# Two-block sequence model on one core: the last output tile formed by token halves of 256 columns

## The chip, the core and the metric

The kernel runs on one core of a Trainium2 chip. TensorE (PE in the rows; PEld is its weight load), VectorE (DVE), ScalarE (ACT), GpSimd (POOL) and the DMA queue of SyncE (SP) each run their own list of instructions in order, and wait for each other through semaphores. The metric is the device time of one execution in microseconds. A comparison of two versions of this kernel can tell some 0.2% (3.8 us) from no change.

## The reference

Two transformer blocks follow each other, for 512 tokens with 1024 channels. What matters here is the very end, the gated feed-forward layer of the second block and the norm that closes the model:

```
def ffn_sublayer(h, w_ffn_in, w_ffn_down):
    gate, up = jnp.split(h @ w_ffn_in, 2, axis=-1)
    return (jax.nn.silu(gate) * up) @ w_ffn_down
...
def second_block(...):
        ...
        h = rms_norm_2(x, norm_ffn_w[i]) * (1.0 + scale) + shift
        x = x + gate * ffn_sublayer(h, w_ffn_in[i], w_ffn_down[i])
    return rms_norm_2(x, final_norm_w)
```

The norm divides each token's 1024 channels by the root of their mean square, so no channel of a token can be written out before the last channel of that token is known. It sums over channels only: one token does not need another.

## The kernel before

Activations lie transposed: 128 channels on the partitions, 512 tokens along the free dimension, and eight such tiles (`KD = 8`) make up the 1024 channels. `xT` holds the residual x. Matrix products are made in split precision: each weight unit (128 rows by 8 times 128 columns) and each activation tile is split into an upper and a lower part, and for each of the contraction tiles TensorE runs three matmuls of 512 columns, w_hi by hi, w_lo by hi and w_hi by lo, each with a weight load of its own.

The down projection `ffn_down` contracts over 22 tiles (`F_TILES`), so an output tile takes three weight units (8 + 8 + 6 contraction tiles) and 66 matmuls. There are eight output tiles, n = 0 to 7. The function `project_split` (called `project` in `pe_ffn2`) waits for each unit in turn, just before the first matmul that uses it:

```
                for u in range(-(-n // 8)):
                    ...
                    unit[0] += 1
                    pe.wait_ge(*at_count("split", unit[0] - unsplit[0]))
```

The units come from HBM through a ring of six slots. In this part of the program GpSimd splits them, in `pool_split`: it waits until the unit has landed and until the home of its upper part is free (L2689 and L2690), writes the upper part into that home (L2692, tile `hi_late` or `hi_ring`), then the lower part back into the ring slot (L2694, tile `lo_ring`), and raises `split`. There are three homes for upper parts, used in turn (`homes=3`; `hi_ffn[(u - FFN_FIRST) % 3]`), so the upper part of a unit can be written only when the unit three before it has been used up. The order on every engine is the order in which the code is written; there is no scheduler.

After each output tile, DVE adds gate times y to the residual (L2586), ACT squares the result into `hT` (L2592), and DVE adds the squares of tiles 1 to 6 onto tile 0, one tile late (`dve_add_squares`, L2598). After the last output tile TensorE sums over the partitions with a matrix of ones in two full-precision matmuls, one of the added squares and one of tile 7's (`norm_added`); ACT forms the reciprocal root as Ln and Exp (L2603, L2605, in `act_std`); DVE scales the eight tiles of x into `hT` (L2624, in `dve_norm`), and SP stores each of them, 256 KB (L3099).

Of the kernel before, what the change touches and what calls it, by code (L numbers as in the profile page):

```python
# [11 lines left out]
ALU = mybir.AluOpType  # L12
ACT = mybir.ActivationFunctionType
# [4 lines left out]
P = 128  # L18
T = 512
D = 1024  # L20
LN_EXP = "natural_log_exp_and_others"
KD = D // P
TT = T // P
RING = 6
# [21 lines left out]
F_TILES = 22  # L46
# [219 lines left out]
def two_block_program(nc, x_d, w_d, mod_w_d, c_d, col_d, con_d, sma_d, lora_d, combine_d, h_d, y_d, x_kept_d, out_d):  # L266
    with ExitStack() as ctx:
        signals = {}

        def S(name):  # L270

            while name in GOES_ON:
                name = GOES_ON[name][0]
            if name not in signals:
                signals[name] = ctx.enter_context(nc.semaphore(name))
            return signals[name]

        def at_count(name, n):

            semaphore = S(name)  # L280
            while name in GOES_ON:
                name, before = GOES_ON[name]
                n = n + before
            return semaphore, n
# [14 lines left out]
        xT = sb("xT", [P, KD, T])  # L299
# [27 lines left out]
        def column(name, i=0, rows=P):  # L327
            return col[0:rows, COL[name] + i:COL[name] + i + 1]
# [94 lines left out]
        at = {}  # L423
# [2116 lines left out]
        ffn_hi_r = halves("ffn_act_hi", "arena", 12288, F_TILES, T)  # L2540
        ffn_h_hi_r = halves("ffn_h_hi", "arena", 23552, KD, T)

        def pe_ffn2(pe, mm, take, project, project_both, norm_added):
            h_tiles = [(ffn_h_hi_r[:, k, :], hT_r[:, k, :]) for k in range(KD)]
            project_both([(("ffn_gate", 0), ("ffn_silu", 1), None), (("ffn_up", 0), ("ffn_act", 1), None)], h_tiles, "norm_ffn2_h")
            for n in range(1, F_TILES):
                project(("ffn_gate", n), ("ffn_silu", n + 1), h_tiles, None, None)
                project(("ffn_up", n), ("ffn_act", n + 1), h_tiles, None, None)
            act_tiles = [(ffn_hi_r[:, k, :], ffn_act_r[:, k, :]) for k in range(F_TILES)]
            for n in range(KD):  # L2550
                project(("ffn_down", n), ("x_ffn2", n + 1), act_tiles, "ffn_lo", list(range(1, F_TILES + 1)) if n == 0 else None)
                if n == 0:
                    out = take(("norm_out2", "sum"), ("norm_out2_std", 1))
            norm_added("norm_out2", out)

        def act_ffn2(act, steps):
            def upper(n):
# [13 lines left out]
        def dve_ffn2(dve, steps):  # L2571
            def lower(n):
                dve.wait_ge(*at_count("ffn_hi", n + 1))
                dve.tensor_tensor(ffn_act_r[:, n, :], ffn_act[:, n, :], ffn_hi_r[:, n, :].bitcast(F32), ALU.subtract).then_inc(S("ffn_lo"), 1)

            for n in range(F_TILES):
                dve.wait_ge(*at_count("ffn_silu", n + 1))
                dve.wait_ge(*at_count("unit_done", at[("unit", "ffn_up", n)]))
                dve.tensor_tensor(ffn_act[:, n, :], ffn_silu[:, n % 2, :], bank[at[("ffn_up", n)]][:, :], ALU.mult).then_inc(S("ffn_act"), 1)  # L2579
                if n:  # L2580
                    lower(n - 1)
            lower(F_TILES - 1)
            dve.wait_ge(*at_count("mod", 6))
            for n in range(KD):
                dve.wait_ge(*at_count("unit_done", at[("unit", "ffn_down", n)]))
                dve.scalar_tensor_tensor(xT[:, n, :], bank[at[("ffn_down", n)]][:, :], mod[:, G_3 + n:G_3 + n + 1], xT[:, n, :],  # L2586
                                         ALU.mult, ALU.add).then_inc(S("x_ffn2"), 1)
                if n > 1:
                    dve_add_squares(dve, "norm_out2", n - 1)

        def act_square(act, name, k):
            act.activation(hT[:, k, :], xT[:, k, :], ACT.Square).then_inc(S(name + "_square"), 1)  # L2592
# [1 line left out]
        def dve_add_squares(dve, name, k):  # L2594
            dve.wait_ge(*at_count(name + "_square", k + 1))
            if k > 1:
                dve.wait_ge(*at_count(name + "_added", k - 1))
            dve.tensor_tensor(hT[:, 0, :], hT[:, 0, :], hT[:, k, :], ALU.add).then_inc(S(name + "_added"), 1)  # L2598

        def act_std(act, steps, name, eps="eps_norm", into=1):  # L2600

            act.wait_ge(*at_count(name + "_sum", 1))
            steps.mark(act.activation(rstd[:, into, :], bank[at[(name, "sum")]][:, :], ACT.Ln, bias=column(eps), scale=1 / D))  # L2603
            steps.wait()
            act.activation(rstd[:, into, :], rstd[:, into, :], ACT.Exp, scale=-0.5).then_inc(S(name + "_std"), 1)  # L2605
# [108 lines left out]
        def _(pe):  # L2714
# [25 lines left out]
            def project_split(key, freed_by, rhs, ready, counts, b=None):  # L2740
# [19 lines left out]
                    last.then_inc(S("unit_done"), 1)  # L2760
                at[("unit",) + key] = unit[0]

            def project_both(keys, rhs, ready, beside=None):

                outs, pairs = [], []
                for key, freed_by, b in keys:
                    pairs.append([w.rearrange("p (k n) -> p k n", k=8) for w in (hi_unit(unit[0]), ring_r[:, unit[0] % RING, :])])
                    unit[0] += 1
                    at[("unit",) + key] = unit[0]
                pe.wait_ge(*at_count("split", unit[0] - unsplit[0]))  # L2770
                for key, freed_by, b in keys:
                    outs.append(take(key, freed_by, b))
                for k in range(KD):
                    pe.wait_ge(*at_count(ready, k + 1))
                    if beside is not None:
                        beside(k)
                    hi, lo = rhs[k]
                    for out, (w_hi, w_lo) in zip(outs, pairs):
                        mm(out[:, :], w_hi[:, k, :], hi, k == 0, False)
                        mm(out[:, :], w_lo[:, k, :], hi, False, False)  # L2780
                        last = mm(out[:, :], w_hi[:, k, :], lo, False, k == KD - 1)
                        if k == KD - 1:
                            last.then_inc(S("unit_done"), 1)
# [143 lines left out]
            unsplit[0] = unit[0] - (SPLIT_1 - FIRST)  # L2927
            rotation[0] = 6
            pe_mix2(pe, mm, flip, take, project_split, project_both, norm_added, rotation)
            pe_ffn2(pe, mm, take, project_split, project_both, norm_added)  # L2930
            at["splits"] = unit[0] - at["first_split"]


# [1 line left out]
        def _(sp):  # L2935
# [158 lines left out]
            for u in range(total % RING):  # L3094
                sp.wait_ge(*at_count("unit_done", (rounds - 1) * RING + u + 1))
                sp.dma_start(ring[:, u, :], w_d[rounds * RING + u]).then_inc(S(f"landed{u}"), 16)
            for k in range(KD):
                sp.wait_ge(*at_count("norm_out2_h", k + 1))
                sp.dma_start(out_d[:, k * T:k * T + T], hT[:, k, :]).then_inc(S("stored"), 16)  # L3099
            sp.wait_ge(*at_count("stored", 16 * KD))  # L3100

        @block.scalar
        def _(act):
# [80 lines left out]
            act_std(act, steps, "norm_ffn2")  # L3184
            act_shift_split(act, "norm_ffn2", SH_3, ffn_h_hi_r)
            act_ffn2(act, steps)
            for k in range(KD):
                act.wait_ge(*at_count("x_ffn2", k + 1))
                act_square(act, "norm_out2", k)
            act_std(act, steps, "norm_out2")  # L3190


        @block.vector
        def _(dve):
# [113 lines left out]
            dve.wait_ge(*at_count("x_mix2", KD))  # L3308
            dve_norm(dve, steps, "norm_ffn2", "norm_ffn_w_2", SC_3, between=lambda k: dve_lower(dve, "norm_ffn2", SH_3, ffn_h_hi_r, k))
            dve_ffn2(dve, steps)  # L3310
            dve.wait_ge(*at_count("x_ffn2", KD))
            dve_norm(dve, steps, "norm_out2", "final_norm_w_2", None)


        @block.gpsimd
# [177 lines left out]
```

## Time and profile before

| | |
|---|---|
| median of 3 runs | 1911.18 us (1910.63 to 1914.32) |
| the profiled execution: its own time | 1916.36 us |
| its span in the trace | 1914.6 us |
| TensorE busy (matmul) | 1736.7 us, 91% of the span |
| DVE, POOL, ACT busy | 1011.0, 863.1, 552.0 us (53%, 45%, 29%) |
| mean granted clock of TensorE | 0.956 of 2.4 GHz |

The engines' shares are means over a long program with many stages. The change lies in its last 28 us, so the rows below are of that stretch, with a few from elsewhere that show how long shapes take which the stretch does not hold. The records of successive matmuls overlap (each is drawn some 0.4 us long, and the next starts 0.23 us later), so the distance between starts is what a matmul costs in a stream.

### The profile page before, as it was taken

What the parts mean: (1) busy time and instruction counts of PE and PEld (TensorE: products, weight loads), DVE (VectorE), ACT (ScalarE), POOL (GpSimd) and SP (SyncE); (2) the same over time, 40 slices, a digit from 0 to 9 for tenths busy, and PEclk for the clock granted to TensorE, in tenths of its full rate; (3) what the DMA queues carried; (4) which work ended last, traced back from release to release, by engine and by line L of the source; (5) the groups of instructions that cost most, each with busy time, mean ns of one, the idle gap of its engine ahead of it and who ended that gap; (6) DMA issues with size and microseconds to landing.
All of it is one profiled execution on the core that took longest, in us unless ns stands there. A gap on an engine that the chain in (4) does not pass through costs nothing.

```text
span 1914.6 us, 27018 instructions
## 1 busy us (share of the span) xinstructions
PE 1736.7 (91%) x10884; PEld 1280.5 (67%) x10884; DVE 1011.0 (53%) x1385; ACT 552.0 (29%) x995; POOL 863.1 (45%) x408
## 2 busy tenths in 40 slices
PE   6999888998697775999989899999999899999997
PEld 4867658877233332687767667677777688888885
DVE  6576896645011103495867958665798832222112
ACT  4341462423222223324434424564000120100000
POOL 0421226342111103044343342424898968778884
PEclk8989989999799988999999999999999999999999
DMA  8821223445799997122221222213457223233331
GB/s 296 327 89 56 66 78 115 137 152 204 288 419 420 418 417 288 56 88 79 65 77 56 66 66 64 69 55 121 154 198 258 99 77 99 89 99 99 100 99 66
DMA packets 68662, 290.55 MB, mean 152 GB/s; under 512 B 9664, under 2 KB 9664, under 8 KB 56256
## 3 DMA queue, kind: packets, MB, share of 16 engines
q1 hardware_dynamic: 61776, 271.53, 39.8%
q10 hardware_dynamic: 2160, 8.91, 1.2%
q0 software_dynamic: 4608, 8.40, 1.2%
q8 instruction: 90, 1.47, 0.3%
q14 instruction: 28, 0.23, 0.0%
HBM read 282.25 MB, written 14.94 MB: 155 GB/s over the span
## 4 chain that ended last, share of the span: by engine, by line
PE 50%; issue 18%; POOL 13%; DMA 9%; DVE 6%; ACT 3%; POOLq 0%; ACTq 0%; DVEq 0%; SPq 0%
PE bank L2721 49%; DMA arena<-weights_dram 8%; POOL lo_ring L2664 6%; POOL hi_ring L2692 4%; POOL lo_ring L2694 3%; PE bank L2725 1%; DVE arena L2311 1%; DMA arena<-h_dram,slot_table 0%; DVE hT L2624 0%; DVE arena L1112 0%; DVE arena L2382 0%; DMA xT<-x_dram 0%; DVE arena L1151 0%; ACT arena L1452 0%; DMA h_dram<-arena 0%
## 5 line engine op out<-in xcount | busy, mean ns | idle before, releaser
L2664 POOL TENSOR_TENSOR lo_ring<-ring,hi_ring 128x1024 fp32r<-128x1024 f32 x52 | 153.6, 2958 | 232.8 <-ACT hi_ring L2658 232.8
L2721 PE MATMUL bank<-h_lo,hi_ring 128*128 128x512 f32 x648 | 257.2, 397 | 0.0
L2721 PE MATMUL bank<-arena 64*64 64x64 f32 (+4 forms) x1880 | 205.4, 364 | 45.2 <-DMA arena<-weights_dram 35.9
L2721 PE MATMUL bank<-mix_h_hi,lo_ring 128*128 128x512 f32 x576 | 230.4, 400 | 0.0
L2694 POOL TENSOR_TENSOR lo_ring<-ring,hi_ring 128x1024 fp32r<-128x1024 f32 x77 | 208.8, 2711 | 6.0
L2721 PEld LDWEIGHTS bank<-arena 64*64 64x64 f32 (+2 forms) x1880 | 107.5, 157 | 128.4 <-issue 110.4
L2721 PE MATMUL bank<-mix_h_hi,hi_ring 128*128 128x512 f32 x416 | 168.6, 405 | 19.1 <-POOL lo_ring L2664 8.6
L2692 POOL TENSOR_TENSOR hi_ring<-ring,col 128x1024 fp32r<-128x1024 f32 x77 | 159.2, 2068 | 55.7 <-PE bank L2721 55.2
L2311 DVE SCALAR_TENSOR_TENSOR arena<-bank,col,arena 128x511 f32<-128x511 f32 (+14 forms) x240 | 156.5, 723 | 0.0
L2721 PEld LDWEIGHTS bank<-h_lo,hi_ring 128*128 128x128 f32 x648 | 123.2, 190 | 27.9
L2721 PE MATMUL bank<-ffn_h_hi,lo_ring 128*128 128x512 f32 x352 | 139.2, 395 | 0.0
L2721 PEld LDWEIGHTS bank<-mix_h_hi,lo_ring 128*128 128x128 f32 x576 | 110.8, 192 | 25.3 <-issue 0.5
L2579 DVE TENSOR_TENSOR arena<-arena,bank 128x512 f32<-128x512 f32 x22 | 15.1, 688 | 190.2 <-PE bank L2721 190.2
L2664 POOL TENSOR_TENSOR lo_ring<-ring,hi_con 128x1024 fp32r<-128x1024 f32 x18 | 52.3, 2905 | 137.8 <-ACT hi_con L2658 137.8
L1811 POOL DMA_INDIRECT y_dram<-arena,slot_table x16 | 16.0, 1002 | 206.0 <-DVE arena L1769 206.0
L2721 PEld LDWEIGHTS bank<-mix_h_hi,hi_ring 128*128 128x128 f32 x416 | 79.5, 191 | 43.7 <-issue 10.9
L2721 PE MATMUL bank<-ffn_h_hi,hi_ring 128*128 128x512 f32 x232 | 91.5, 394 | 0.0
L3212 DVE SCALAR_TENSOR_TENSOR arena<-arena,late 128x1024 f32<-128x1024 f32 x46 | 75.0, 1647 | 22.9 <-DMA arena<-mod_weights_dram 22.7
L1265 POOL TENSOR_TENSOR arena<-xT,con 128x256 f32<-128x256 f32 x48 | 51.3, 1091 | 72.7 <-DVE xT L1166 48.0
L2664 POOL TENSOR_TENSOR lo_ring<-ring,hi_ring_1a 128x1024 fp32r<-128x1024 f32 x10 | 26.8, 2678 | 125.7 <-ACT hi_ring_1a L2658 125.7
L2725 PE MATMUL bank<-con,arena 128*128 128x128 f32 x320 | 50.8, 307 | 35.0 <-DVE arena L1786 15.6
L1758 DVE TENSOR_TENSOR arena<-arena,bank 128x256 f32<-128x256 f32 x16 | 6.7, 421 | 141.5 <-ACT arena L1725 141.5
(446 smaller groups left out, 3909.5 us busy)
## 6 DMA issues: line engine op xcount, KB each, us to landing
ring<-weights_dram SPq DMA_DIRECT2D x200, 512.0 KB, 3.6
arena<-weights_dram SPq DMA_DIRECT2D x61, 1024.0 KB, 25.5
arena<-mod_weights_dram SPq DMA_DIRECT2D x54, 512.0 KB, 4.5
late<-mod_weights_dram SPq DMA_DIRECT2D x42, 512.0 KB, 3.6
ring<-weights_dram SPq DMA_DIRECT2D x15, 1024.0 KB, 28.7
hT<-weights_dram SPq DMA_DIRECT2D x10, 1024.0 KB, 28.8
late<-weights_dram SPq DMA_DIRECT2D x5, 1024.0 KB, 28.3
arena<-y_dram ACTq DMA_DIRECT2D x8, 512.0 KB, 7.0
```

The source lines that it names most:

```text
L1265: pool.tensor_tensor(four(level_t[:, q, :]), four(ab[:, q, 0:256]), constant("levels", l, 64).rearrange("p (a t) -> p a t", a=1).broadcast ...
L1758: dve.tensor_tensor(sparse_prod, sparse_silu, bank[2 + 4 * par][:, 2 * P:4 * P], ALU.mult).then_inc(S("sparse_prod"), 1)
L1811: pool.indirect_dma_start(out=y_d, out_offset=bass.IndirectOffsetOnAxis(ap=slot_table[:, PAIRS + p:PAIRS + p + 1], axis=0), in_=y_rows[:, ...
L2311: dve.scalar_tensor_tensor(conv_y[:, k, back:T], u[:, 0:T - back], w, conv_y[:, k, back:T], ALU.mult, ALU.add).then_inc(S("conv_y"), 1)
L2579: dve.tensor_tensor(ffn_act[:, n, :], ffn_silu[:, n % 2, :], bank[at[("ffn_up", n)]][:, :], ALU.mult).then_inc(S("ffn_act"), 1)
L2664: pool.tensor_tensor(ring_r[:, u % RING, :], ring[:, u % RING, :], hi_unit(u).bitcast(F32), ALU.subtract).then_inc(S("split"), 1)
L2692: pool.tensor_tensor(hi, w, column("zero").broadcast_to([P, UNIT]), ALU.add).then_inc(S("split_hi"), 1)
L2694: pool.tensor_tensor(ring_r[:, u % RING, :], w, hi.bitcast(F32), ALU.subtract).then_inc(S("split"), 1)
L2721: return pe.matmul(out, lhsT, rhs, start=start, stop=stop, skip_group_check=True)
L2725: return pe.matmul(out, x, ident, start=True, stop=True, is_transpose=True, skip_group_check=True)
L3212: dve.scalar_tensor_tensor(w, w, 1.0, silu_c2 if 48 <= i < MOD_OUT else silu_c, ALU.mult, ALU.mult, accum_out=mod[:, mod_column(i):mod_col ...
```

## The change

The last output tile (n = 7) is computed as two passes over the same 22 contraction tiles, the first for tokens 0 to 255, the second for tokens 256 to 511, each of 66 matmuls of 256 columns into a bank of its own. The sums of squares, Ln and Exp, the scaling and the stores follow for each half. The two sum matmuls of the first half stand inside the second half's stream, behind its contraction tiles 0 to 5 and 0 to 11. The squares of tile n are added straight behind x of tile n, not one tile late. The result goes into an area of its own (`out_h`, half by half), the eight stores become five (three of 512 KB, two of 256 KB), and the output is laid out half by half in HBM and turned back on the host.

The core of the diff:

```
-            for n in range(KD):
+            for n in range(KD - 1):
                 project(("ffn_down", n), ("x_ffn2", n + 1), act_tiles, "ffn_lo", list(range(1, F_TILES + 1)) if n == 0 else None)
-                if n == 0:
-                    out = take(("norm_out2", "sum"), ("norm_out2_std", 1))
-            norm_added("norm_out2", out)
+            outs = [take(("norm_out2", "sum", half), ("norm_out2_std", half + 1)) for half in range(2)]
+
+            def sums(half, k):
+                t = HALVES[half]
+                pe.wait_ge(*(at_count("norm_out2_square", KD + half) if k else at_count("norm_out2_added", KD - 2)))
+                last = mm(outs[half][:, t], ones, hT[:, k, t], k == 0, k > 0)
+                if k:
+                    last.then_inc(S("norm_out2_sum"), 1)
+
+            ys, parts = project_halves(("ffn_down", KD - 1), ("x_ffn2", KD + 1), act_tiles)
+            for half in range(2):
+                t = HALVES[half]
+                for i, (w_hi, w_lo, hi, lo) in enumerate(parts):
+                    if half and i == 6:
+                        sums(0, 0)
+                    if half and i == 12:
+                        sums(0, KD - 1)
+                    mm(ys[half][:, t], w_hi, hi[:, t], i == 0, False)
+                    mm(ys[half][:, t], w_lo, hi[:, t], False, False)
+                    last = mm(ys[half][:, t], w_hi, lo[:, t], False, i == F_TILES - 1)
+                last.then_inc(S("unit_done"), 1 + half)
+            sums(1, 0)
+            sums(1, KD - 1)
...
+            def project_halves(key, freed_by, rhs):
+
+                parts = []
+                for i, (hi, lo) in enumerate(rhs):
+                    if i % 8 == 0:
+                        w_hi, w_lo = (w.rearrange("p (k n) -> p k n", k=8) for w in (
+                            hi_unit(unit[0]), ring_r[:, unit[0] % RING, :]))
+                        unit[0] += 1
+                    parts.append((w_hi[:, i % 8, :], w_lo[:, i % 8, :], hi, lo))
+                pe.wait_ge(*at_count("split", unit[0] - unsplit[0]))
+                at[("unit",) + key] = unit[0]
+                return [take(key + (half,), freed_by) for half in range(2)], parts
...
-                if n > 1:
-                    dve_add_squares(dve, "norm_out2", n - 1)
+                if n:
+                    dve_add_squares(dve, "norm_out2", n)
...
+            last_x(0)
+            out_rows(0)
+            last_x(1)
+            out_rows(1)
...
+            stores = [(0, 0, 4), (0, 4, 8), (1, 0, 4), (1, 4, 6), (1, 6, 8)]
...
+            for half, t in enumerate(HALVES):
+                act.wait_ge(*at_count("x_ffn2", KD + half))
+                act.activation(hT[:, KD - 1, t], xT[:, KD - 1, t], ACT.Square).then_inc(S("norm_out2_square"), 1)
+                act.wait_ge(*at_count("norm_out2_sum", half + 1))
+                steps.mark(act.activation(rstd[:, 1, t], bank[at[("norm_out2", "sum", half)]][:, t], ACT.Ln, bias=column("eps_norm"), scale=1 / D))
+                steps.wait()
+                act.activation(rstd[:, 1, t], rstd[:, 1, t], ACT.Exp, scale=-0.5).then_inc(S("norm_out2_std"), 1)
```

`last_x(half)` is the residual addition of tile 7 for one half, `out_rows(half)` the eight scalings of one half.

On TensorE, this is the last output tile before (`split` is raised once for each unit that GpSimd has split; `hi_ring` and `hi_late` are homes of upper parts; `ones` lies in `con`). The rows that carry a wait, and the last matmul of the tile:

```order
L2721 MATMUL bank3<-ffn_act_hi_87,hi_ring_2_51 128x512 [waits inv,split]
...
L2721 MATMUL bank3<-ffn_act_hi_87,hi_late_53 128x512 [waits split]
...
L2721 MATMUL bank3<-ffn_act_hi_87,hi_ring_2_51 128x512 [waits split]
...
L2721 MATMUL bank3<-ffn_act_lo_86,hi_ring_2_51 128x512
L2721 MATMUL bank4<-hT,con 128x512 [waits level]
L2721 MATMUL bank4<-hT,con 128x512 [waits norm_out_square]
```

And the same stretch now, again the rows with a wait and the last matmul of each half:

```order
L2762 MATMUL bank4<-ffn_act_hi_87,hi_ring_2_51 128x256 [waits inv,split,pairs]
...
L2762 MATMUL bank4<-ffn_act_lo_86,hi_ring_2_51 128x256
...
L2762 MATMUL bank2<-hT,con 128x256 [waits level]
...
L2762 MATMUL bank2<-hT,con 128x256 [waits norm_out_square]
...
L2762 MATMUL bank5<-ffn_act_lo_86,hi_ring_2_51 128x256
L2762 MATMUL bank3<-hT,con 128x256 [waits level]
L2762 MATMUL bank3<-hT,con 128x256 [waits norm_out_square]
```

The three waits for `split`, one ahead of each unit, have become one, ahead of the first matmul, and it is for the count that stood at the third.

On DVE, the end of the program before (the last two additions for tiles 6 and 7, then the scaling):

```order
L2586 SCALAR_TENSOR_TENSOR xT<-bank,mod,xT 128x512 [waits unit_done]
L2598 TENSOR_TENSOR hT<-hT 128x512 [waits level,norm_out_square]
L2586 SCALAR_TENSOR_TENSOR xT<-bank,mod,xT 128x512 [waits unit_done]
L2598 TENSOR_TENSOR hT<-hT 128x512 [waits level,norm_out_square]
L2624 SCALAR_TENSOR_TENSOR hT<-xT,col,rstd 128x512 [waits norm_out_std,inv]
L2624 SCALAR_TENSOR_TENSOR hT<-xT,col,rstd 128x512 x7
```

And now:

```order
L2639 TENSOR_TENSOR hT<-hT 128x512 [waits level,norm_out_square]
L2617 SCALAR_TENSOR_TENSOR xT<-bank,mod,xT 128x256 [waits unit_done]
L2624 SCALAR_TENSOR_TENSOR arena<-xT,col,rstd 128x256 [waits norm_out_std]
L2624 SCALAR_TENSOR_TENSOR arena<-xT,col,rstd 128x256 x7
L2617 SCALAR_TENSOR_TENSOR xT<-bank,mod,xT 128x256 [waits unit_done]
L2624 SCALAR_TENSOR_TENSOR arena<-xT,col,rstd 128x256 [waits norm_out_std]
L2624 SCALAR_TENSOR_TENSOR arena<-xT,col,rstd 128x256 x7
```

The addition of squares that stood behind tile 7 has moved ahead of it, and the second half's residual addition stands behind the first half's eight scalings.

## Rows read from the trace of the kernel before

**Rows 1.** Chain that ended last, from 1880 us: start, length, what.

```profile
1879.78 21.82 PE bank L2721 x94
...
1907.92 3.98 DVE hT L2624 x6
```

**Rows 2.** Timeline from 1901 us: start, length, engine, line, operation, idle before.

```profile
1901.19 0.40 PE L2721 MATMUL bank<-ffn_act_lo,hi_ring 128*128 128x512 f32 x1
1901.63 0.75 DVE L2586 SCALAR_TENSOR_TENSOR xT<-bank,mod,xT 128x512 f32<-128x512 f32 x1 [12.62 <-PE bank L2721]
1902.29 0.68 DVE L2598 TENSOR_TENSOR hT<-hT 128x512 f32<-128x512 f32 x1
1902.41 0.63 ACT L2592 ACTIVATE hT<-xT 128x512 f32<-128x512 f32 x1 [14.68 <-DVE xT L2586]
...
1903.03 1.99 PE L2721 MATMUL bank<-hT,con 128*128 128x512 f32 x4 [1.44 <-DVE hT L2598]
1903.57 0.19 PEld L2721 LDWEIGHTS bank<-hT,con 128*128 128x128 f32 x1 [0.24 <-issue]
1904.00 0.19 PEld L2721 LDWEIGHTS bank<-hT,con 128*128 128x128 f32 x1 [0.24 <-issue]
1905.05 0.69 ACT L2603 ACTIVATE rstd<-bank,col 128x512 f32<-128x512 f32 x1 [2.01 <-PE bank L2721]
1905.77 0.63 ACT L2605 ACTIVATE rstd<-rstd 128x512 f32<-128x512 f32 x1
1906.50 5.39 DVE L2624 SCALAR_TENSOR_TENSOR hT<-xT,col,rstd 128x512 f32<-128x512 f32 x8 [3.53 <-ACT rstd L2605]
1907.28 4.97 SPq L3099 DMA_DIRECT2D out_dram<-hT  x8
```

**Rows 3.** DMA issues from 1895 us: count, KB each, us from issue to landing.

```profile
out_dram<-hT SPq DMA_DIRECT2D x8, 256.0 KB, 2.3
```

**Rows 4.** Timeline of POOL from 1881 us: the splits of tile 7's second and third unit.

```profile
1882.23 1.89 POOL L2692 TENSOR_TENSOR hi_late<-ring,col 128x1024 fp32r<-128x1024 f32 x1 [1.24 <-PE bank L2721]
1884.21 2.40 POOL L2694 TENSOR_TENSOR lo_ring<-ring,hi_late 128x1024 fp32r<-128x1024 f32 x1
1886.56 1.89 POOL L2692 TENSOR_TENSOR hi_ring<-ring,col 128x1024 fp32r<-128x1024 f32 x1
1888.53 2.75 POOL L2694 TENSOR_TENSOR lo_ring<-ring,hi_ring 128x1024 fp32r<-128x1024 f32 x1
```

**Rows 5.** Timeline of PE around 1886 us: last matmul of tile 6, first of tile 7.

```profile
1885.88 0.39 PE L2721 MATMUL bank<-ffn_act_lo,hi_ring 128*128 128x512 f32 x1
1886.12 0.39 PE L2721 MATMUL bank<-ffn_act_hi,hi_ring 128*128 128x512 f32 x1
```

**Rows 6.** Stretches around idle times of PE: busy us (instructions) by engine, granted clock, DMA.

```profile
core 0: us, PE busy (x) PEld busy (x) DVE busy (x) ACT busy (x) POOL busy (x), PEclk, DMA share, GB/s
1525.95:1529.50 3.55, 0.00 (x0) 0.00 (x0) 2.25 (x3) 2.04 (x3) 3.47 (x3) 1.00 0.00 0
1529.60:1532.00 2.40, 0.00 (x0) 0.00 (x0) 2.40 (x3) 0.72 (x1) 1.08 (x1) 0.50 0.00 0
1532.10:1536.40 4.30, 4.30 (x10) 3.40 (x11) 4.30 (x7) 2.18 (x3) 0.00 (x0) 0.50 0.00 0
...
988.10:993.60 5.50, 5.50 (x13) 4.39 (x14) 0.69 (x1) 1.30 (x2) 4.56 (x2) 0.50 0.00 0
...
772.15:775.20 3.05, 3.05 (x8) 2.05 (x9) 3.05 (x6) 1.44 (x2) 0.00 (x0) 0.50 0.02 5
```

**Rows 7.** Timelines from 469.2 us: back-to-back transposes of 128 columns and their weight loads.

```profile
470.12 3.69 PE L2725 MATMUL bank<-con,xT 128*128 128x128 f32 x32
...
470.01 3.56 PEld L2725 LDWEIGHTS bank<-con,xT 128*128 128x128 f32 x32
```

**Rows 8.** Instructions of 256 columns elsewhere: a pair on DVE, and ACT's group by shape.

```profile
178.17 0.87 DVE L677 SCALAR_TENSOR_TENSOR arena<-arena,bank 128x256 f32<-128x256 f32 x2 [4.49 <-PE bank L2721]
...
L1039 ACT ACTIVATE xT<-bank 128x256 f32<-128x256 f32 x8 | 2.6, 381 | 15.7 <-PE bank L2721 15.7
```

More of the change, by code:

```diff
@@ L2541, in two_block_program, with pe_ffn2 @@
         ffn_h_hi_r = halves("ffn_h_hi", "arena", 23552, KD, T)
-        def pe_ffn2(pe, mm, take, project, project_both, norm_added):
+        HALVES = [slice(0, T // 2), slice(T // 2, T)]
+        out_h = area(23552, 2, KD, T // 2)
+        def pe_ffn2(pe, mm, take, project, project_both, project_halves):
             h_tiles = [(ffn_h_hi_r[:, k, :], hT_r[:, k, :]) for k in range(KD)]
@@ L2583, in dve_ffn2 @@
             dve.wait_ge(*at_count("mod", 6))
-            for n in range(KD):
+            for n in range(KD - 1):
                 dve.wait_ge(*at_count("unit_done", at[("unit", "ffn_down", n)]))
@@ L2587, in dve_ffn2, with last_x, out_rows @@
                                          ALU.mult, ALU.add).then_inc(S("x_ffn2"), 1)
-                if n > 1:
-                    dve_add_squares(dve, "norm_out2", n - 1)
+                if n:
+                    dve_add_squares(dve, "norm_out2", n)
+            def last_x(half):
+                n, t = KD - 1, HALVES[half]
+                dve.wait_ge(*at_count("unit_done", at[("unit", "ffn_down", n)] - 2 + 2 * half))
+                dve.scalar_tensor_tensor(xT[:, n, t], bank[at[("ffn_down", n, half)]][:, t], mod[:, G_3 + n:G_3 + n + 1], xT[:, n, t],
+                                         ALU.mult, ALU.add).then_inc(S("x_ffn2"), 1)
+            def out_rows(half):
+                t = HALVES[half]
+                dve.wait_ge(*at_count("norm_out2_std", half + 1))
+                for k in range(KD):
+                    dve.scalar_tensor_tensor(out_h[:, half, k, :], xT[:, k, t], column("final_norm_w_2", k), rstd[:, 1, t],
+                                             ALU.mult, ALU.mult).then_inc(S("norm_out2_h"), 1)
+            last_x(0)
+            out_rows(0)
+            last_x(1)
+            out_rows(1)
         def act_square(act, name, k):
@@ L2929, in _ @@
             pe_mix2(pe, mm, flip, take, project_split, project_both, norm_added, rotation)
-            pe_ffn2(pe, mm, take, project_split, project_both, norm_added)
+            pe_ffn2(pe, mm, take, project_split, project_both, project_halves)
             at["splits"] = unit[0] - at["first_split"]
@@ L3096, in _ @@
                 sp.dma_start(ring[:, u, :], w_d[rounds * RING + u]).then_inc(S(f"landed{u}"), 16)
[L3097 to L3100, printed above, removed]
+            stores = [(0, 0, 4), (0, 4, 8), (1, 0, 4), (1, 4, 6), (1, 6, 8)]
+            for half, lo, hi in stores:
+                sp.wait_ge(*at_count("norm_out2_h", KD * half + hi))
+                to = (KD * half + lo) * (T // 2)
+                sp.dma_start(out_d[:, to:to + (hi - lo) * (T // 2)], out_h[:, half, lo:hi, :].rearrange("p k t -> p (k t)")).then_inc(S("stored"), 16)
+            sp.wait_ge(*at_count("stored", 16 * len(stores)))
         @block.scalar
@@ L3186, in _ @@
             act_ffn2(act, steps)
-            for k in range(KD):
+            for k in range(KD - 1):
                 act.wait_ge(*at_count("x_ffn2", k + 1))
                 act_square(act, "norm_out2", k)
-            act_std(act, steps, "norm_out2")
+            for half, t in enumerate(HALVES):
[5 more added lines that the diff above has]
+                act.activation(rstd[:, 1, t], rstd[:, 1, t], ACT.Exp, scale=-0.5).then_inc(S("norm_out2_std"), 1)
         @block.vector
@@ L3491 @@
     y = r.results[0]["out_dram"]
[L3492 removed]
+    return np.ascontiguousarray(np.asarray(y).reshape(P, 2, KD, T // 2).transpose(1, 3, 2, 0)).reshape(1, T, D)
```

3 lines of the change are left out of this document (removed).

## The prediction

> **What bounds the kernel now.** I read the views from the end backwards. The chain of waits shows TensorE without a gap up to the end of the last output tile, and then a tail on other engines that ends with DVE's scaling [rows 1]. The timeline gives the pieces of that tail [rows 2]: the last matmul starts at 1901.19, DVE's residual addition at 1901.63 (0.44 later, the matmul's way through), then the square on ACT, two sums on TensorE, Ln, Exp, eight scalings, eight stores. The last store is issued at 1907.28 + 4.97 - 0.33 = 1911.92 (a store's issue lasts a third of a us) and lands 2.3 later [rows 3], at 1914.2. So the tail lasts 1914.2 - 1901.63 = 12.6 us, in which TensorE works for two. That is what halves can shorten: half of the tail's work would lie under the second half's matmuls.
>
> The second thing to read is GpSimd. Tile 7 starts on TensorE at 1886.12 [rows 5], but the split of its third unit starts only at 1886.56 and its lower part is there at 1888.53 + 2.75 = 1891.28 [rows 4]. The reason is in the code: there are three homes for upper parts, the third unit of tile 7 takes the home of the third unit of tile 6, and that one is in use until tile 6's last matmul (started at 1885.88) is done. Before, nobody notices: the third unit is needed after 48 matmuls, 11 us into the tile.
>
> **The change part by part.** All sums are against the profiled execution, whose own time is 1916.36 us; that is 5.2 above the median of the runs, and I carry the difference over to the median of 1911.18.
>
> *The wait moved ahead (a loss).* `project_halves` counts all three units and then waits once, for the last count, ahead of its first matmul. The stretch that hid the third split is gone. The first matmul can start when GpSimd is done, at 1891.28 and some hundredths for the signal, not at 1886.12: **+5.2 us**. GpSimd cannot be earlier, since its start hangs on tile 6's end, and nothing else stands in TensorE's queue that could be done meanwhile. Queued behind this wait are both halves and all the sums, so everything after it moves.
>
> *The clock after the wait (a loss).* Such a gap costs more than its length here. In the stretch before 1532 TensorE idles for 6.1 us; its granted clock reads 1.00 at first and 0.50 from 1529.6 on, and after work resumes it stays at 0.50 for another 4.3 us, in which ten matmuls run, 0.43 each against 0.23 elsewhere [rows 6]. The two other rows of low clock follow idle times of 5.7 and 4.0 us and last 5.5 and 3.05 us of work. [...] The gap here, from the end of tile 6's last record (1886.28) to 1891.3, is 5.0 us, so the first half should start at 1.2 GHz. A matmul of 256 columns then takes half of 0.43, 0.215, in place of 0.12 (below), so 44% of the low stretch is lost: 1.3 us by the shortest row, 2.4 by the longest; I take the middle one, **+1.9**. The lower end of the unknown is 0, if the clock doesn't fall.
>
> *Twice as many matmuls of half the columns.* Before, 65 distances from 1886.12 to 1901.19 are 15.07 us, 0.232 each [rows 2, 5]. Now there are 131 distances. No row shows one of these matmuls at 256 columns. If the cost goes with the columns it is 0.116; if all that exceeds 512 columns at 2.4 GHz (0.213) is a fixed part of 0.0185, it is 0.107 + 0.0185 = 0.125. What could spoil it is the weight load, which each matmul still needs in full: loads of 128 columns follow each other at (3.56 - 0.14) / 31 = 0.110 us where the matmuls are short [rows 7] (0.14 is about one load's length there), so they just fit under. I take 0.120: 131 x 0.120 - 15.07 = **+0.65** (0.13 to 1.3).
>
> The Trainium skill has a rule for this distance ("TensorE: Matmul & The Clock Gate", section "Back-to-back issue gap"): columns divided by the clock plus 2.5 ns, which would be an estimated 0.109 us at 256 columns. By the same rule 512 columns would take 0.216, and the trace has 0.232, so it does not hold for these matmuls; by it the whole sum would be 1.4 us lower.
>
> *The first half's sums inside the second half.* Two full-precision sums of 256 columns, two records each. A record of 512 columns takes 1904.00 - 1903.57 = 0.43 [rows 2], so one of 256 takes 0.215, and four take **+0.86** that TensorE spends before the second half ends. Their waits cost nothing: the squares they need are there within some 1.4 us of the first half's end, and the second sum stands 36 matmuls (4.3 us) into the second half.
>
> *The tail, now of one half (the gain).* Residual addition: a DVE instruction of 256 columns lasts 0.48, and a second follows after 0.87 - 0.48 = 0.39 [rows 8]. ACT needs 0.38 at 256 columns [rows 8], against 0.63 at 512; I take 0.38 for Square and Exp and 0.44 for Ln (0.69 less the same 0.25). One sum remains behind the second half's square (that of the added squares is done before); four records took 1.99, that is 4 x 0.43 and 0.27 of way through, so one sum of two records is 2 x 0.215 + 0.27 = 0.70. With 0.03 for each signal as before and 0.1 ahead of the scaling: 0.51 + 0.41 + 0.73 + 0.47 + 0.48 = 2.60. Eight scalings: 7 x 0.39 + 0.48 + 0.03 = 3.24. The last store is again 256 KB: 2.3. In all 8.1 against 12.6: **-4.45**. The stores of the first half and SP's fewer issues lie under this and cost nothing; SP has no other work left.
>
> *DVE's order (a loss).* The second half's residual addition is queued behind the first half's eight scalings. Counted from the second half's first matmul: first half's sum done at 36 x 0.12 + 0.86 + 0.27 = 5.45, Ln and Exp and their signals 0.97, eight scalings 3.12: DVE is free at 9.55. The second half's result is there at 65 x 0.12 + 0.86 + 0.44 = 9.10. So **+0.45** (0.3 to 0.6 for the two matmul costs). The addition of squares that moved ahead of tile 7 costs nothing: DVE is idle for 12.6 us before tile 7's result [rows 2].
>
> Sum: 5.2 + 1.9 + 0.65 + 0.86 + 0.45 - 4.45 = **+4.6 us**, 0.24%: 1911.18 + 4.6 = 1915.8 (1921.0 for the profiled execution).
>
> **The rivals.**
>
> *The gap costs only its length.* If the clock stays at 1.00 through the gap, the 1.9 goes: +2.7, 1913.9, within 0.2%. For it: a gap of 5.0 us is shorter than the 6.1 of the clearest row. Against it: the shorter gap of 4.0 us also ended at 0.50 [rows 6].
>
> *The third split is not waited for (the other side).* If the wait is met when tile 6 ends, the change is worth 4.6 - 5.2 - 1.9 = -2.5: 1908.7, not slower, still within 0.2%. It decides from the point where gap and clock together cost less than 2.5 us; half of GpSimd's two instructions would have to be done before tile 6's end. For it: spans on POOL are rough. Against it: the upper part starts at 1886.56, a quarter of a us after that home became free, and both parts together take 4.7 us in every row [rows 4].
>
> *The weight load is not hidden at 256 columns.* Then each matmul costs load and columns, 0.110 + 0.116 = 0.226: 131 x 0.226 - 15.07 = +14.5 in place of 0.65. DVE's order costs nothing then, and the low clock some 0.5 less: 4.6 + 13.9 - 0.45 - 0.5 = +17.5, 1928.7. For it: the load's record, 0.19 long [rows 2], no longer fits under 0.12. Against it: in the transposes a matmul follows every 0.110 us, load and 128 columns together [rows 7], and before, load records of 0.19 and 0.232 per matmul leave no room for a load in series.
>
> The Trainium skill speaks for this rival on the same page, in the section "The mechanism" of its part on packing small matmuls: a weight load overlaps a running matmul only if it goes to another row group, and here all loads take all rows. The trace disagrees: in series, load and 512 columns would exceed 0.232.
>
> **How the numbers follow.** Forecast (gap and low clock): 0.65. Gap alone: 0.17. No gap: 0.09. Load in series: 0.09. A measurement of this kernel can tell about 0.2%, 3.8 us, from no change, so slower means above 1915.0. Of the forecast's 0.65 some 0.52 lies above that line (the matmul cost and the clock's rows move it by about 1 us either way); with the serial load's 0.09 and 0.03 of the second case slower has 0.64. No gap gives at most -2.5 and a little, so faster has 0.05, and 0.31 is left for no difference. The range reaches down to the gap without loss of clock at the cheapest matmuls (+2.7 - 0.5 = +2.2, 1913.4) and a us or so for the spread of the runs, up to the dearest clock and matmuls (+5.8, 1917.0) and two for a matmul cost above both bounds: 1912.0 to 1919.0. It leaves out the no-gap and serial-load cases.
>
> **What would show it.** Right: TensorE idle for some 5 us ahead of the first matmul of 256 columns, released by POOL's `lo_ring`; a granted clock of 0.50 in the first half; 0.12 us between matmuls after that; DVE's second addition starting straight behind the first half's eighth scaling; 8.1 us from that addition to the last landing. Wrong: no idle stretch of TensorE near 1886; a distance of 0.2 us or more at a clock of 1.00; or a tail much longer than 8 us, if the stores or the small ACT and DVE instructions don't shrink as their rows say.

## The result and the profile after

The changed kernel takes 1916.77 us (median of 8 runs, 1914.55 to 1918.62), the kernel before beside it 1911.66 (8 runs, 1908.84 to 1915.42). The ratio is 1.0023 with a 95% interval of 1.0014 to 1.0032: slower by 0.23%, some 4.4 us. The profiled execution of the changed kernel took 1917.97 us, with a span of 1916.3.

The traces measure the change more sharply than the times, if one stretch is cut out that holds all of it: from the start of tile 6's last matmul (the last instruction that is alike in both kernels) to the landing of the last store. I call it the **end stretch**. Before it lasts 28.4 us (1885.88 [rows 5] to 1914.2), after 32.8 (1883.11 to 1915.9): +4.4 us. Where the stretch starts differs from one execution to the next (1883.11 here; 1886.38 and some 1884 in two kernels below whose code up to there is the same), so lengths are compared here and not start times. The tiles before it are alike: from the first matmul of tile 0 of the down projection to the last of tile 6 it is 106.91 or 106.92 us in each of the eight traces of this document.

The totals of the page hide this: TensorE's share and GpSimd's are the same as before.

```profile
span 1916.3 us, 27167 instructions
PE 1738.4 (91%) x10954; PEld 1285.3 (67%) x10954; DVE 1014.8 (53%) x1394; ACT 552.8 (29%) x998; POOL 858.3 (45%) x408
```

The timeline of TensorE at the border of tiles 6 and 7 answers to [rows 5]. Columns: start, length, engine, line, operation, and in brackets the idle time before and what ended it.

```profile
1883.11 0.40 PE L2762 MATMUL bank<-ffn_act_lo,hi_ring 128*128 128x512 f32 x1
1888.63 0.52 PE L2762 MATMUL bank<-ffn_act_hi,hi_ring 128*128 128x256 f32 x1 [5.12 <-issue]
1888.95 0.42 PE L2762 MATMUL bank<-ffn_act_hi,lo_ring 128*128 128x256 f32 x1
1889.16 0.41 PE L2762 MATMUL bank<-ffn_act_lo,hi_ring 128*128 128x256 f32 x1
...
1892.12 0.28 PE L2762 MATMUL bank<-ffn_act_hi,lo_ring 128*128 128x256 f32 x1
...
1897.91 0.29 PE L2762 MATMUL bank<-ffn_act_lo,hi_ring 128*128 128x256 f32 x1
```

Before, the next matmul started 0.24 after tile 6's last. Now TensorE stands still for 5.12 us. The profile writes "issue", that is, it saw no event that ended the idle time; the cause has to be found on the engine that is waited for. The timeline of POOL, answering to [rows 4], has it:

```profile
1881.43 2.39 POOL L2735 TENSOR_TENSOR lo_ring<-ring,hi_late 128x1024 fp32r<-128x1024 f32 x1
1883.78 1.89 POOL L2733 TENSOR_TENSOR hi_ring<-ring,col 128x1024 fp32r<-128x1024 f32 x1
1885.75 2.67 POOL L2735 TENSOR_TENSOR lo_ring<-ring,hi_ring 128x1024 fp32r<-128x1024 f32 x1
```

The lower part of the third unit is ready at 1885.75 + 2.67 = 1888.42, and 0.21 later the first matmul starts. The second unit (the first of the three lines) is ready at 1883.82, 4.6 us before the third. So the wait is for the third split, as predicted.

The stretches around the gap, answering to [rows 6] (busy us of each engine with instructions, granted clock, DMA):

```profile
core 0: us, PE busy (x) PEld busy (x) DVE busy (x) ACT busy (x) POOL busy (x), PEclk, DMA share, GB/s
1883.50:1888.55 5.05, 0.01 (x1) 0.00 (x0) 1.98 (x2) 0.63 (x1) 4.84 (x3) 1.00 0.00 2
...
1888.70:1892.05 3.35, 3.35 (x16) 3.35 (x17) 0.00 (x0) 0.00 (x0) 0.00 (x0) 0.50 0.00 0
1892.10:1900.10 8.00, 8.00 (x70) 8.00 (x69) 0.48 (x1) 0.42 (x1) 0.00 (x0) 1.00 0.01 2
```

Through the idle time the clock reads 1.00; as soon as TensorE works again it reads 0.50 (1.2 GHz), for 3.4 us; then 1.00 (2.4 GHz). In the low stretch the matmuls follow every 0.21 us (from 1888.95 to 1889.16 in the timeline above), behind it every 0.12.

The tail, answering to [rows 2] (timeline from the second half's last matmul to Ln):

```profile
1906.63 0.28 PE L2762 MATMUL bank<-ffn_act_lo,hi_ring 128*128 128x256 f32 x1
...
1907.51 0.48 DVE L2617 SCALAR_TENSOR_TENSOR xT<-bank,mod,xT 128x256 f32<-128x256 f32 x1
1907.62 6.18 SPq L3155 DMA_DIRECT2D out_dram<-arena  x4
1908.03 0.42 ACT L3248 ACTIVATE hT<-xT 128x256 f32<-128x256 f32 x1 [3.72 <-DVE xT L2617]
...
1909.23 0.47 ACT L3250 ACTIVATE rstd<-bank,col 128x256 f32<-128x256 f32 x1 [0.79 <-PE bank L2762]
```

And the DMA issues behind it, answering to [rows 3] (count, KB each, median us from issue to landing), and SP's wait for the last of them to land (us in total, times, longest):

```profile
out_dram<-arena SPq DMA_DIRECT2D x3, 512.0 KB, 2.7
out_dram<-arena SPq DMA_DIRECT2D x2, 256.0 KB, 2.5
```

```profile
SPq L267 <- DMA out_dram<-arena: 2.1, 1, 2.1
```

The last store is issued at 1907.62 + 6.18 - 0.33 = 1913.47 and lands at 1915.90, 2.1 us after its issue has ended, so the tail from the residual addition is 8.4 us against 12.6 before. The tail is 4.2 us shorter; the gap and the clock eat more than that.

The chain of waits, answering to [rows 1], reads the same story backwards (start, length, what):

```profile
1884.31 4.32 issue
1888.63 14.73 PE bank L2762 x106
...
1904.34 3.26 DVE arena L2624 x8
1907.60 0.41 DVE xT L2617
```

Two things in it are new: 4.32 us of nothing ahead of tile 7, and eight scalings of the first half (arena) directly ahead of the second half's addition (xT). The chain leaves TensorE at 1903.36 although TensorE works until 1907: it is DVE that is late at the end, as predicted.

### The profile page after: what moved, and what is told of

Same layout as the page of the kernel before. It is cut to its first block, busy times and chain, and to the rows that moved or that the text cites. A ratio compares the mean times of both kernels' runs of the same rounds, so it can differ in the third digit from the quotient of the medians.

```text
span 1916.3 us, 27167 instructions
## 1 busy us (share of the span) xinstructions
PE 1738.4 (91%) x10954; PEld 1285.3 (67%) x10954; DVE 1014.8 (53%) x1394; ACT 552.8 (29%) x998; POOL 858.3 (45%) x408
## 4 chain that ended last, share of the span: by engine, by line
PE 50%; issue 19%; POOL 13%; DMA 9%; DVE 6%; ACT 3%; POOLq 0%; ACTq 0%; SPq 0%; DVEq 0%
PE bank L2762 49%; DMA arena<-weights_dram 8%; POOL lo_ring L2705 6%; POOL hi_ring L2733 4%; POOL lo_ring L2735 3%; PE bank L2766 1%; DVE arena L2311 1%; DMA arena<-h_dram,slot_table 0%; DVE arena L1112 0%; DVE arena L2382 0%; DMA xT<-x_dram 0%; DVE arena L2624 0%; DVE arena L1151 0%; ACT arena L1452 0%; DMA h_dram<-arena 0%
## 5 line engine op out<-in xcount | busy, mean ns | idle before, releaser
L2762 PE MATMUL bank<-arena 64*64 64x64 f32 (+4 forms) x1880 | 201.0, 355 | 45.3 <-DMA arena<-weights_dram 35.8
```

What stands on the lines that cost most here:

```text
L2762: return pe.matmul(out, lhsT, rhs, start=start, stop=stop, skip_group_check=True)
```

## The experiments

The theory is that of the prediction: one wait for three splits, placed ahead of the first matmul, opens a gap as long as the third split is late; the gap brings a stretch of low clock; halves gain in the tail and lose a little in the stream. The rivals are those of the prediction, and one that the result by itself would allow: that halves are slower of themselves (more matmuls, sums in the stream, more small instructions), and the wait matters little.

**The waits apart.** Only the wait is undone: each of the first half's three groups of contraction tiles waits for its own unit.

```
-                pe.wait_ge(*at_count("split", unit[0] - unsplit[0]))
...
-                    parts.append((w_hi[:, i % 8, :], w_lo[:, i % 8, :], hi, lo))
+                    parts.append((w_hi[:, i % 8, :], w_lo[:, i % 8, :], hi, lo, unit[0] - unsplit[0]))
...
-                for i, (w_hi, w_lo, hi, lo) in enumerate(parts):
+                for i, (w_hi, w_lo, hi, lo, ready) in enumerate(parts):
+                    if not half and i % 8 == 0:
+                        pe.wait_ge(*at_count("split", ready))
```

> The change with the three waits for split put back where they were: one ahead of each unit, in the first half only. Theory (the wait moved ahead is what costs, the halves themselves gain): the gap of 5.3 us ahead of the first matmul of 256 columns goes, and the 0.50 clock with it (3.4 us of it, some 1.5 us lost); the third unit is needed 48 x 0.118 = 5.7 us into the tile and ready 5.2 us into it, so there is no new wait. 4.4 - 5.3 - 1.5 = -2.4 us against the kernel before, ratio 0.9988. Rival (the halves themselves lose, through twice the matmuls, the sums in the stream and DVE's order, and the gap was slack that something else would fill): ratio 1.002, as the changed kernel.

Measured: 1909.68 us against 1913.32 for the kernel before; ratio 0.9979, interval 0.9967 to 0.9991. The end stretch is 25.9 us (1886.38 to 1912.28), 2.5 shorter than before. Timeline of TensorE at the border, then the stretch behind it, then POOL's last split:

```profile
1886.38 0.39 PE L2764 MATMUL bank<-ffn_act_lo,hi_ring 128*128 128x512 f32 x1
1886.61 0.28 PE L2764 MATMUL bank<-ffn_act_hi,hi_ring 128*128 128x256 f32 x1
```

```profile
1886.70:1894.40 7.70, 7.70 (x67) 7.70 (x66) 1.99 (x2) 0.63 (x1) 4.97 (x3) 1.00 0.01 3
```

```profile
1889.02 2.72 POOL L2737 TENSOR_TENSOR lo_ring<-ring,hi_ring 128x1024 fp32r<-128x1024 f32 x1
```

No gap, no low clock. So halves without the early wait gain, and the wait alone turns a gain of 2.5 us into a loss of 4.4. The third unit is ready at 1889.02 + 2.72 = 1891.74 and needed 48 matmuls into the tile, at 1886.61 + 48 x 0.118 = 1892.3: before, it was ready at 1891.28 [rows 4] and needed at 1886.12 + 48 x 0.232 = 1897.3 [rows 5], so the cover has shrunk from 6 us to half a us.

**One wait alone.** The other way about: the kernel before, tile 7 in 512 columns, with nothing changed but that its first unit's wait is for all three.

```
-            def project_split(key, freed_by, rhs, ready, counts, b=None):
+            def project_split(key, freed_by, rhs, ready, counts, b=None, ahead=0):
...
-                    pe.wait_ge(*at_count("split", unit[0] - unsplit[0]))
+                    if not (ahead and u):
+                        pe.wait_ge(*at_count("split", unit[0] + ahead - unsplit[0]))
```

(`ahead` is 2 for n = 7 and 0 elsewhere.)

> The kernel before, with one thing of the change alone: tile 7, still of 512 columns, waits once for all three of its units. Theory: a gap of 5.2 us ahead of tile 7, then a clock of 0.50 for 3 to 6 us, in which a matmul of 512 columns takes 0.43 and not 0.23, so 1.4 to 2.8 us more: +6.6 to +8.0 us, ratio 1.0035 to 1.0042. Rival (the gap is not what costs): within 1 us of the kernel before, ratio 1.000.

Measured: ratio 1.0024, interval 1.0009 to 1.0039; the end stretch 35.1 us (1882.95 to 1918.01), 6.7 longer than before. The times alone leave room for anything from 1.7 to 7.5 us; the trace decides. Waits of TensorE from 1870 us on (total, times, longest), and the stretches around the gap:

```profile
PE bank L2721 <- POOL lo_ring L2694: 5.0, 1, 5.0
```

```profile
1883.50:1888.30 4.80, 0.00 (x0) 0.00 (x0) 2.56 (x2) 0.63 (x1) 4.67 (x3) 1.00 0.00 0
1888.45:1891.75 3.30, 3.30 (x8) 2.62 (x9) 0.00 (x0) 0.00 (x0) 0.00 (x0) 0.50 0.00 0
1891.90:1895.20 3.30, 3.30 (x16) 2.68 (x15) 0.00 (x0) 0.00 (x0) 0.00 (x0) 1.00 0.00 0
```

The same gap, and here the profile names its cause, which in the changed kernel it wrote as "issue". The same 3.3 us at 0.50, with 8 matmuls where the next 3.3 us have 16: half of 3.3, some 1.6 us, is lost there, and with the 5.0 of the gap that makes the 6.7.

**The gap filled.** The changed kernel with 21 matmuls of 512 columns, on data that is there already, ahead of the wait; they add nothing to the output.

```
+            for i in range(21):
+                mm(outs[0][:, :], act_tiles[0][0][:, 0:P], act_tiles[i][0], True, True)
             ys, parts = project_halves(("ffn_down", KD - 1), ("x_ffn2", KD + 1), act_tiles)
```

> The changed kernel with 21 matmuls of 512 columns added ahead of its wait for split; what they write is overwritten later. They last 21 x 0.232 = 4.9 us and end before the split is there, so the gap keeps its length and only TensorE's idleness goes. Theory (the low clock costs some 1.5 us): granted clock 1.00 throughout, 1.5 us less than the changed kernel, +2.9 us against before, ratio 1.0015. Rival (the gap costs only its length, the low clock nothing): as the changed kernel, ratio 1.0023.

Measured: ratio 1.0015, interval 1.0001 to 1.0028; the end stretch 31.2 us (1885.62 to 1916.82), +2.8 against before and -1.6 against the changed kernel. Timeline of TensorE and the stretches:

```profile
1885.86 4.95 PE L2764 MATMUL bank<-ffn_act_hi 128*128 128x512 f32 x21
1891.05 0.39 PE L2764 MATMUL bank<-ffn_act_hi,hi_ring 128*128 128x256 f32 x1 [0.25 <-POOL lo_ring L2737]
```

```profile
1886.00:1891.10 5.10, 4.85 (x23) 3.67 (x21) 1.99 (x2) 0.63 (x1) 4.92 (x3) 1.00 0.01 2
1891.15:1894.50 3.35, 3.35 (x29) 3.35 (x30) 0.00 (x0) 0.00 (x0) 0.00 (x0) 1.00 0.03 5
```

The wait ends nearly as late as in the changed kernel (the first matmul of 256 columns stands 5.43 us behind tile 6's last one, there 5.52), but the clock stays at 1.00, and in the 3.35 us behind it 29 matmuls have records where the changed kernel has 16. From the tile's first matmul to its last it is 16.50 us here (1891.05 to 1907.55) and 18.00 there (1888.63 to 1906.63). That separates the clock from the gap: 1.5 of the 1.6 us are the clock's part, the rest is the wait that ends 0.1 earlier. The times of the two kernels can't tell 1.6 us apart; the traces can.

**The addition first.** On top of the waits apart, the second half's residual addition stands ahead of the first half's eighth scaling.

```
                 for k in range(KD):
+                    if not half and k == KD - 1:
+                        last_x(1)
...
             out_rows(0)
-            last_x(1)
             out_rows(1)
```

> The kernel with the waits apart, and on DVE the second half's residual addition put ahead of the first half's eighth scaling in place of behind it. Theory (DVE's order costs 0.4 us): the addition starts 0.44 after the second half's last matmul, and the end comes 0.4 us earlier than with the waits apart alone: -2.8 us against before, ratio 0.9985. Rival (the addition's place is not on the path, the second half's result comes later than DVE is free): no difference to the waits apart.

Measured: 1910.9 us, ratio 0.9981, interval 0.9964 to 0.9997; the end stretch 25.5 us (1883.94 to 1909.44), 0.4 shorter than with the waits apart. The last matmul of the tile and the timeline of DVE, first with the waits apart, then here:

```profile
1903.01 0.28 PE L2764 MATMUL bank<-ffn_act_lo,hi_ring 128*128 128x256 f32 x1
```

```profile
1900.72 3.26 DVE L2626 SCALAR_TENSOR_TENSOR arena<-xT,col,rstd 128x256 f32<-128x256 f32 x8 [5.62 <-ACT rstd L3253]
1903.89 0.48 DVE L2619 SCALAR_TENSOR_TENSOR xT<-bank,mod,xT 128x256 f32<-128x256 f32 x1
```

```profile
1900.58 0.28 PE L2765 MATMUL bank<-ffn_act_lo,hi_ring 128*128 128x256 f32 x1
```

```profile
1898.28 2.86 DVE L2628 SCALAR_TENSOR_TENSOR arena<-xT,col,rstd 128x256 f32<-128x256 f32 x7 [5.62 <-ACT rstd L3254]
1901.06 0.48 DVE L2619 SCALAR_TENSOR_TENSOR xT<-bank,mod,xT 128x256 f32<-128x256 f32 x1
1901.45 0.47 DVE L2628 SCALAR_TENSOR_TENSOR arena<-xT,col,rstd 128x256 f32<-128x256 f32 x1
```

The last matmul started at 1903.01 there and at 1900.58 here, so the addition follows it after 0.88 and after 0.48. The queue on DVE was a real price, and one scaling less ahead of it is 0.4 us. Against the waits apart alone the times show no difference, as is to be expected of 0.4 us. Both kernels are faster than the kernel before, and by their ratios to it (0.9979 and 0.9981 against 1.0023, intervals apart) than the changed one.

**Quarters.** On top of the waits apart, each half in two passes of 128 columns, 264 matmuls in all; one profiled run.

```
-                t = HALVES[half]
-                for i, (w_hi, w_lo, hi, lo) in enumerate(parts):
+                for part in range(2):
+                    t = slice((2 * half + part) * P, (2 * half + part + 1) * P)
+                    for i, (w_hi, w_lo, hi, lo, ready) in enumerate(parts):
...
```

> The kernel with the waits apart, and tile 7's matmuls cut once more: four passes of 66 matmuls of 128 columns, two passes for each half; all else stays by halves. Theory (the weight load runs beside the matmul, and 256 columns lie just above what a load needs): the distance between matmuls doesn't halve to 0.06 us but stops at the load's 0.11, so 264 x 0.11 = 29.0 us in place of 132 x 0.118 = 15.6, and the end stretch is some 13 us longer than with the waits apart (0.4 given back, since DVE then waits for the second half). Rival (the cost goes with the columns all the way down): 264 x 0.06 = 15.8 us, no difference to the waits apart.

Measured: 1923.24 us against 1916.32 before beside it; the end stretch 39.1 us (1882.05 to 1921.17), 13.2 longer than with halves and waits apart. The stretch of the first half, the second half's residual addition, and from the kernel before, earlier in the program, matmuls of a single column that have a weight load of 128 columns each:

```profile
1882.10:1896.70 14.60, 14.60 (x132) 14.55 (x131) 1.99 (x2) 0.63 (x1) 5.22 (x3) 1.00 0.01 2
```

```profile
1912.77 0.48 DVE L2620 SCALAR_TENSOR_TENSOR xT<-bank,mod,xT 128x256 f32<-128x256 f32 x1 [2.44 <-PE bank L2765]
```

```profile
469.00 1.25 PE L2721 MATMUL bank<-con,hT 128*128 128x1 f32 x10
```

132 matmuls in 14.60 us are 0.111 each at the full clock, hardly less than the 0.119 of twice the columns. That is the distance of the transposes [rows 7], and of the matmuls of a single column: ten of them from 469.00 to the first transpose at 470.12 [rows 7] are 0.112 each, at a granted clock of 1.00. So at 128 columns and fewer the columns no longer count, and a matmul with its load costs 0.11. That the load sets this price is an inference; it is the distance of the loads in [rows 7], but no run has the load without its matmul, and that the loads' records fill the stretch without a break tells nothing, since they do so at 256 columns as well (8.00 of 8.00 us in the changed kernel). The tile takes 1.8 times as long (1882.28 to 1912.46, with the waits apart 1886.61 to 1903.01). DVE now waits for TensorE (2.4 us) and no longer the other way round. The Trainium skill ("TensorE: Matmul & The Clock Gate", section "LDWEIGHTS (loading the stationary operand)") counts a load as its columns divided by 1.2 in ns, 107 ns for 128; the 0.111 is close to it.

**The squares early.** The kernel before, with only the addition of squares moved: each tile's squares are added straight behind its x, so that tile 6's stand ahead of tile 7, as in the change.

```
-                if n > 1:
-                    dve_add_squares(dve, "norm_out2", n - 1)
+                if 0 < n < KD - 1:
+                    dve_add_squares(dve, "norm_out2", n)
```

> The kernel before, with one thing of the change alone: the squares of tile n are added straight behind x of tile n, so that the first of the two sums at the end no longer waits for an addition. Theory: that sum runs under tile 7's residual addition and square, and the tail from the residual addition to the last landing shrinks from 12.6 by two records of 0.43, to 11.8 us. Rival (the first sum is hidden in any case, the second one's square is what is waited for): 12.6 us as before.

Measured: 1912.35 us against 1916.32 in one run each, which is no proof at this size; the end stretch 27.6 us (1882.68 to 1910.27), 0.8 shorter than before. Timeline of the tail:

```profile
1898.22 1.02 PE L2721 MATMUL bank<-hT,con 128*128 128x512 f32 x2
1898.42 0.75 DVE L2586 SCALAR_TENSOR_TENSOR xT<-bank,mod,xT 128x512 f32<-128x512 f32 x1 [12.61 <-PE bank L2721]
...
1899.89 1.12 PE L2721 MATMUL bank<-hT,con 128*128 128x512 f32 x2 [0.65 <-ACT hT L2592]
...
1902.50 5.39 DVE L2624 SCALAR_TENSOR_TENSOR hT<-xT,col,rstd 128x512 f32<-128x512 f32 x8 [3.33 <-ACT rstd L2605]
```

From the addition to the scalings it is 4.08 us, against 4.87 before [rows 2]: the first sum now runs while DVE still adds, and only the second stands behind the square. So 0.8 of the 2.5 us that the waits apart gained can be had without halves, and halves on top of it gain 27.6 - 25.9 = 1.7 us.

## Why the prediction was right

The forecast of 1915.8 us and the measured 1916.77 differ by 1.0 us, and the times of one kernel spread by more. What matters is whether the terms hold. In the trace of the changed kernel, against the end stretch before:

| term | predicted | measured | from |
|---|---|---|---|
| wait moved ahead | +5.2 | +5.29 | first matmul at 1888.63, due 1883.11 + 0.23 |
| low clock | +1.9 | +1.59 | 16 distances from 1888.63 to 1892.12, 3.49 in place of 16 x 0.1187 |
| twice as many matmuls | +0.65 | +0.48 | 131 x 0.1187 - 15.07 |
| first half's sums in the stream | +0.86 | +0.86 | two pairs, 0.43 each in the stream |
| DVE's order | +0.45 | +0.44 | addition at 1907.51, due 1906.63 + 0.44 |
| tail | -4.45 | -4.22 | 8.39 against 12.61 |
| sum | +4.6 | +4.4 | end stretch 32.78 against 28.36 |

(0.1187: the 115 distances from 1892.12 to 1906.63 at the full clock, less 0.86 for the sums, 13.65 / 115.)

*The wait.* Right in size and cause: the gap is there with halves and without (one wait alone), and goes with the wait (waits apart). Two readings behind it were off, without harm to the sum. I had the third split's start hang on tile 6's end. That is a limit in the code, but [rows 4] show no idle time of GpSimd ahead of the third split (no bracket at 1886.56): the second unit's lower part had lasted until 1886.61, and it is so in all eight traces. GpSimd's own queue held the third split some 0.3 us longer than its home did. And the two parts of a split do not take 4.7 us in every row: it is 4.4 for the second unit and 4.7 for the third.

*The clock.* Right in kind. I took the middle one of the three earlier low stretches; this one, 3.4 us, is close to the shortest of the three (3.05), and costs 1.6 by its rows, 1.5 by the filled gap (there too the first distance is 0.1 longer than the next ones). I passed over other low stretches of the kernel before; one of them stands behind an idle time of 5.5 us and ahead of back-to-back matmuls of 512 columns, as in the one wait alone (columns as in [rows 6]):

```profile
1089.30:1092.60 3.30, 3.30 (x8) 2.63 (x9) 3.30 (x7) 0.00 (x0) 0.00 (x0) 0.50 0.00 0
```

By it the term would have been 1.5. But at this place the low clock lasts from 3.3 to 4.6 us after work resumes in the eight traces, so the rows could not size the term better than 1.5 to 2.0, and what a single execution then shows is partly luck. The rival by which the gap costs only its length is out by the filled gap: its 2.7 us is the result of the kernel in which the clock was kept up (2.8).

*The matmuls.* The distance fell from 0.232 to 0.1187, between the two bounds 0.116 and 0.125 and nearer to the one where all goes with the columns. The rival with the load in series (0.226) is out. The Trainium skill's rule on row groups ("TensorE: Matmul & The Clock Gate", section "The mechanism"), on which that rival could lean, is not what these rows show: loads that take all rows run beside the matmuls at 0.232 and at 0.1187 alike, as the same section allows for a load that goes to a background weight buffer.

*The sums and DVE's order.* Right, the second by two errors that cancel: the result of a 256-column matmul is there 0.33 after its start (1897.91 to the first half's addition at 1898.24, in an idle DVE), not 0.44 as at 512 columns, and DVE's wait is 0.55, not 0.45. The experiment with the addition first took back 0.4 of it. The first half's addition:

```profile
1898.24 0.48 DVE L2617 SCALAR_TENSOR_TENSOR xT<-bank,mod,xT 128x256 f32<-128x256 f32 x1 [12.02 <-PE bank L2762]
```

*The tail.* Mis-sized by 0.25 (8.39 and not 8.14): the last store took 2.43 and not 2.3, Square 0.42 and not 0.38 (Exp likewise), Ln 0.47 and not 0.44. ACT's 0.38 was the mean of a group of eight elsewhere [rows 8]; why single ones last longer in this chain was not tried.

*The other side.* That the third split would not be waited for is out by the timeline of POOL. Its price was right all the same: predicted -2.5 without gap and clock, and the kernel with the waits apart has -2.5, with the halved matmuls 0.2 cheaper and the tail 0.25 dearer than in the sum.

The 0.31 for no difference was not too much: 0.23% is near the bound of 0.2%, and the interval reaches below it.

## What to carry to other kernels

When several waits are merged into one, the one that is left is for the last of them, and it stands where the first stood. Read ahead of time when each producer is done and what work used to hide the later ones; here a refactoring that collects the operands first and waits once turned a gain of 2.5 us into a loss of 4.4. Splitting the last tile so that half its tail lies under the other half pays here at 256 columns, where the matmul's price still goes with the columns; matmuls of 128 columns, at nearly the same price each, lose 13.2 us. Halves also shorten the cover of the next producer, so look how much is left (here half a us).

## What the hardware showed that was not expected

The price of a split-precision matmul goes almost wholly with its columns down to 256 (0.232 at 512, 0.1187 at 256), and then hardly at all (0.111 at 128). I had expected a fixed part to show at 256.

The granted clock reads 1.00 all through a gap of 5 us and 0.50 from the first matmuls behind it, for 3.3 to 3.4 us in both kernels with the gap; it is the matmuls after the gap that pay. Earlier in the program, in the longer gap of [rows 6], the clock had fallen within the idle time. The moment is not tied to the gap, it differs between executions of the same code: after the idle time of 4.0 us near 772 the kernel before finds the clock at 0.50 when work resumes [rows 6], while the changed kernel works from 771.5 on at 1.00 for a us more before it falls:

```profile
771.50:772.50 1.00, 1.00 (x5) 0.67 (x6) 1.00 (x2) 0.46 (x1) 0.00 (x0) 1.00 0.00 0
772.60:775.90 3.30, 3.30 (x9) 2.04 (x9) 3.30 (x6) 1.61 (x3) 0.00 (x0) 0.50 0.02 5
```

So the 3.4 us of low clock here are those of one execution of each kernel, and that the two agree may be chance.

The lower part of a split on GpSimd and DVE's addition of squares are both longer where they overlap. In all eight traces the lower part of the third split, which overlaps that addition, takes 2.67 to 2.75 us, that of the second, which does not, 2.39 or 2.40; the addition takes 1.2 to 2.0 us there and 0.68 when GpSimd is done [rows 2]. The gap is as long as the split is late, so some 0.3 us of it may come from this; no run kept the two apart to test it.

The last store of 256 KB takes 2.43 us to land in the changed kernel, and the same to 0.01 in the four others with halves; with whole rows it is 2.2 to 2.35 in three traces. Whether that is the larger stores ahead of it or the half rows was not tried.
